# Attention with unnormalised probabilities as the stationary side of the value product

## What was changed

The probabilities are no longer multiplied by the reciprocal of their row sum, and the exponential no longer accumulates that sum. In the value product the turned probabilities become the stationary side (128 keys by 128 queries), and a head's values with a 65th column of ones the moving side, so that a head's result has queries on partitions and its row sum in column 64. VectorE takes the reciprocals of the two sums of a pair of heads and multiplies both results by them in one operation; TensorE transposes the 128x128 block of the pair, and VectorE splits that into high and low parts as before. The loops of TensorE and VectorE run one step longer. The probabilities' buffer moves, the ones are written once in each stage, and the semaphores of both stages become one set that counts on.

```diff
--- before.py
+++ after.py
@@ -376,11 +376,19 @@
                     for pair in range(HEADS // 2) for tc in range(t0 // P, T // P) for s in range(2)]
 
 
+        def seen(i):
+
+            return len(attention_units(0)) * i
+
         latent = arena[:, 0:4, :]
         conv_in = arena[:, 4:12, :]
         q_heads, k_heads = arena[:, 12:21, :], arena[:, 21:29, :]
-        values = arena[:, 29:33, :]
-        probs, probs_turned = arena[:, 33:36, :], arena[:, 36:40, :]
+        arena_row = arena.rearrange("p a t -> p (a t)")
+        VD1 = VD + 1
+        values = arena_row[:, 29 * T:29 * T + 4 * HEADS * VD1].rearrange("p (c h v) -> p c h v", c=4, h=HEADS)
+        probs, probs_turned = arena[:, 0:3, :], arena[:, 36:40, :]
+        attended_rows = arena[:, 42, :].rearrange("p (r f) -> p r f", r=4)
+        ROWS_BANK = 3
         latent_rms, latent_rinv = arena[:, 38:40, :], arena[:, 40:42, :]
         rope_parts, rope_tmp = [arena[:, 33, :], arena[:, 34, :]], arena[:, 42, :]
         SCORE_BANKS = (2, 4, 5)
@@ -393,7 +401,6 @@
         q_ml = arena[:, 6:8, :].rearrange("p a (b t) -> p (a b) t", b=2)
         k_ml, v_hg = arena[:, 8:12, :], arena[:, 16:20, :]
         V1 = P + 1
-        arena_row = arena.rearrange("p a t -> p (a t)")
         v_ml = arena_row[:, 38 * T:38 * T + 4 * MH * V1].rearrange("p (c h v) -> p c h v", c=4, h=MH)
         o_gate = arena[:, 20:22, :].rearrange("p a (b t) -> p (a b) t", b=2)
         g_gate = arena[:, 22:24, :].rearrange("p a (b t) -> p (a b) t", b=2)
@@ -889,37 +896,43 @@
                 pe.wait_ge(sem(f"key_moved{tag}"), HEADS)
                 pe.wait_ge(sem(f"query_moved{tag}"), head_moves(len(HEAD_STEPS), t0 == 0))
                 units = attention_units(t0)
-                for n in range(len(units) + 3):
+                for n in range(len(units) + 4):
                     if n < len(units):
                         hd, tc, keys = units[n]
                         if n >= 3:
-                            pe.wait_ge(sem(f"exp{tag}"), n - 2)
+                            pe.wait_ge(sem("exp"), seen(i) + n - 2)
                         nc.tensor.matmul(bank[SCORE_BANKS[n % 3]][:, 0:keys], q_heads[0:QK, hd, tc * P:(tc + 1) * P],
-                                         k_heads[0:QK, hd, 0:keys], start=True, stop=True).then_inc(sem(f"score{tag}"), 1)
+                                         k_heads[0:QK, hd, 0:keys], start=True, stop=True).then_inc(sem("score"), 1)
                     m = n - 2
                     if 0 <= m < len(units):
                         keys = units[m][2]
-                        pe.wait_ge(sem(f"prob{tag}"), m + 1)
+                        pe.wait_ge(sem("exp"), seen(i) + m + 1)
                         if m >= 2:
-                            pe.wait_ge(sem(f"prob_turned_moved{tag}"), m - 1)
+                            pe.wait_ge(sem("prob_turned_moved"), seen(i) + m - 1)
                         for c in range(keys // P):
                             last = nc.tensor.transpose(bank[6 + m % 2][:, c * P:(c + 1) * P],
                                                        probs[:, m % 3, c * P:(c + 1) * P], ident)
-                        last.then_inc(sem(f"prob_turned{tag}"), 1)
+                        last.then_inc(sem("prob_turned"), 1)
                     m = n - 3
                     if 0 <= m < len(units) and m % 2:
                         r, keys = m // 2, units[m][2]
-                        pe.wait_ge(sem(f"prob_turned_moved{tag}"), m + 1)
+                        pe.wait_ge(sem("prob_turned_moved"), seen(i) + m + 1)
                         if r >= 2:
-                            pe.wait_ge(sem(f"attended{tag}"), r - 1)
-                        for c in range(keys // P):
-                            for s in range(2):
-                                hd = units[m - 1 + s][0]
-                                last = nc.tensor.matmul(bank[r % 2][VD * s:VD * s + VD, 0:P], values[:, c, hd * VD:(hd + 1) * VD],
-                                                        probs_turned[:, (m - 1 + s) % 4, c * P:(c + 1) * P], start=c == 0,
-                                                        stop=c == keys // P - 1, skip_group_check=True)
-                        last.then_inc(sem(f"attend_sum{tag}"), 1)
-                pe.wait_ge(sem(f"attended{tag}"), len(units) // 2)
+                            pe.wait_ge(sem("normalised"), seen(i) // 2 + r - 1)
+                        for s in range(2):
+                            hd = units[m - 1 + s][0]
+                            for c in range(keys // P):
+                                last = nc.tensor.matmul(bank[r % 2][:, VD1 * s:VD1 * (s + 1)], probs_turned[:, (m - 1 + s) % 4, c * P:(c + 1) * P],
+                                                        values[:, c, hd, :], start=c == 0, stop=c == keys // P - 1, skip_group_check=True)
+                        last.then_inc(sem("attend_sum"), 1)
+                    m = n - 4
+                    if 0 <= m < len(units) and m % 2:
+                        r = m // 2
+                        pe.wait_ge(sem("normalised"), seen(i) // 2 + r + 1)
+                        if r >= 1:
+                            pe.wait_ge(sem("attended"), seen(i) // 2 + r)
+                        nc.tensor.transpose(bank[ROWS_BANK][:, 0:P], attended_rows[:, r % 4, :], ident).then_inc(sem("rows_turned"), 1)
+                pe.wait_ge(sem("attended"), seen(i) // 2 + len(units) // 2)
                 pe.wait_ge(sem("conv_out"), 4 * i + 4)
                 out_product(f"out{i}", tag, t0, f"norm3{i}")
 
@@ -1377,7 +1390,7 @@
                             nc.scalar.activation(q_heads[0:NOPE, 2 * j + s, t0:], acc[NOPE * s:NOPE * (s + 1), 0:T - t0],
                                                  ACT.Copy, scale=SCALE).then_inc(sem(f"query_moved{tag}"), 1)
                     else:
-                        nc.scalar.activation(values[:, j, :], acc[:, :], ACT.Copy).then_inc(sem(f"query_moved{tag}"), 1)
+                        nc.scalar.activation(values[:, j, :, 0:VD], acc[:, :].rearrange("p (h v) -> p h v", h=HEADS), ACT.Copy).then_inc(sem(f"query_moved{tag}"), 1)
                 convert(AT[f"out{i}", 0], 0)
                 if i == DEPTH - 1 and until is None:
                     act.wait_ge(sem("h_ready"), h_before(f"norm2{i}") + KC)
@@ -1391,20 +1404,19 @@
                         nc.scalar.activation(h_hi[:, 4 + c, t0:], squares[:, c, t0:], ACT.Copy).then_inc(sem("conv_high"), 1)
                     if n < len(units):
                         keys = units[n][2]
-                        act.wait_ge(sem(f"negmax{tag}"), n + 1)
+                        act.wait_ge(sem("negmax"), seen(i) + n + 1)
                         if n >= 3:
-                            act.wait_ge(sem(f"prob_turned{tag}"), n - 2)
+                            act.wait_ge(sem("prob_turned"), seen(i) + n - 2)
                         nc.scalar.activation(probs[:, n % 3, 0:keys], bank[SCORE_BANKS[n % 3]][:, 0:keys], ACT.Exp,
-                                             bias=small[:, n % 4:n % 4 + 1],
-                                             accum_out=small[:, 8 + n % 4:9 + n % 4]).then_inc(sem(f"exp{tag}"), 1)
+                                             bias=small[:, n % 4:n % 4 + 1]).then_inc(sem("exp"), 1)
                     m = n - 2
                     if m >= 0:
                         keys = units[m][2]
-                        act.wait_ge(sem(f"prob_turned{tag}"), m + 1)
+                        act.wait_ge(sem("prob_turned"), seen(i) + m + 1)
                         if m >= 4:
-                            act.wait_ge(sem(f"attend_sum{tag}"), (m - 4) // 2 + 1)
+                            act.wait_ge(sem("attend_sum"), seen(i) // 2 + (m - 4) // 2 + 1)
                         nc.scalar.activation(probs_turned[:, m % 4, 0:keys], bank[6 + m % 2][:, 0:keys], ACT.Copy)\
-                            .then_inc(sem(f"prob_turned_moved{tag}"), 1)
+                            .then_inc(sem("prob_turned_moved"), 1)
                 out_product(f"out{i}", f"norm3{i}", AT[f"up2{i}", 0])
 
             def gate_rows():
@@ -2035,30 +2047,32 @@
                                 .then_inc(sem(f"key_moved{tag}"), 1)
                         if j == 1:
                             rope(1)
+                            own.link(nc.vector.memset(values[:, :, :, VD:VD1], 1.0))
                 convert(AT[f"out{i}", 0], 0)
                 units = attention_units(t0)
-                for n in range(len(units) + 3):
+                for n in range(len(units) + 4):
                     if n < len(units):
                         keys = units[n][2]
-                        dve.wait_ge(sem(f"score{tag}"), n + 1)
+                        dve.wait_ge(sem("score"), seen(i) + n + 1)
                         nc.vector.tensor_reduce(small[:, n % 4:n % 4 + 1], bank[SCORE_BANKS[n % 3]][:, 0:keys],
-                                                axis=AX_X, op=ALU.max, negate=True).then_inc(sem(f"negmax{tag}"), 1)
```

(22 more changed lines are left out.)

## What the kernel has to compute

```python
def attend(q, k, v):
    s = jnp.einsum('bqhd,bkhd->bhqk', q, k, preferred_element_type=jnp.float32) * ATTN_SCALE
    p = jax.nn.softmax(s, axis=-1).astype(v.dtype)
    return jnp.einsum('bhqk,bkhd->bqhd', p, v)
...
    k_all = jnp.concatenate([k_c, k_l], axis=1)
    v_all = jnp.concatenate([v_c, v_l], axis=1)
    att_l = blocked_attend(q_l, k_all, v_all).reshape(b, l, MLA_OUT)
...
    out_l = jnp.concatenate([att_l, conv_l], axis=-1) @ w_out
```

## Baseline

| | |
|---|---|
| median of 3 runs | 2236.86 us (2235.47 to 2237.7) |
| span of the profiled execution (no other time was taken of it) | 2238.9 us |
| busy: TensorE matmul / weight load | 2144.9 us (96%) / 1806.1 us (81%) |
| busy: VectorE / ScalarE / GpSimd | 1507.4 us (67%) / 866.4 us (39%) / 127.7 us (6%) |
| first attention stage, 520.5 to 584.2 us | 63.7 us: TensorE 53.3, its loads 31.9, VectorE 48.2, ScalarE 38.0 busy |
| second attention stage, 1440.4 to 1479.3 us | 38.9 us: TensorE 34.2, its loads 19.9, VectorE 27.0, ScalarE 23.7 busy |

### Profiler output for the unedited kernel

The page is one execution under the profiler, slowest core; times in us unless marked ns, Lnnn a source line. Parts: engine busy times, 40 slices in busy tenths (PEclk is TensorE's granted clock), DMA queues, the critical chain, the costliest instruction groups (busy, mean ns, idle before and its releaser), DMA issues.

```text
span 2238.9 us, 29042 instructions
## 1 busy us (share of the span) xinstructions
PE 2144.9 (96%) x11464; PEld 1806.1 (81%) x11464; DVE 1507.4 (67%) x2610; ACT 866.4 (39%) x1464; POOL 127.7 (6%) x106
## 2 busy tenths in 40 slices
PE   5999999998999999999999999899999998889998
PEld 3888888874688888888888888679998888778888
DVE  2777778757577775656576556767556677658984
ACT  3422222425452222234322234455455355533233
POOL 1000000005000000000000000410010000010001
PEclk8999999999999999999999999999998999999999
DMA  6555555330135555535455553326554232024444
GB/s 260 179 188 192 200 175 212 114 106 36 57 123 194 192 188 199 193 126 178 163 199 196 186 187 105 122 95 226 179 195 146 95 113 95 1 96 152 156 146 148
DMA packets 61415, 342.11 MB, mean 153 GB/s; under 512 B 6624, under 2 KB 8672, under 8 KB 31584
## 3 DMA queue, kind: packets, MB, share of 16 engines
q1 hardware_dynamic: 60096, 338.56, 43.3%
q10 hardware_dynamic: 1184, 1.70, 0.2%
HBM read 339.19 MB, written 1.05 MB: 152 GB/s over the span
## 4 chain that ended last, share of the span: by engine, by line
PE 89%; DVE 7%; ACT 2%; issue 1%; DMA 1%; SPq 0%; ACTq 0%; DVEq 0%
PE bank L575 46%; PE bank L583 23%; PE bank L1089 7%; PE bank L649 3%; PE bank L660 1%; DVE w_lo L1649 1%; PE bank L897 1%; DMA raw<-stream 1%; PE bank L918 1%; ACT w_hi L1139 1%; DVE arena L2127 1%; PE bank L604 1%; DVE arena L2217 1%; PE bank L879 1%; DVE small L2044 1%
## 5 line engine op out<-in xcount | busy, mean ns | idle before, releaser
L1649 DVE TENSOR_TENSOR w_lo<-raw,w_hi 128x1024 fp32r<-128x1024 f32 (+1 forms) x389 | 469.1, 1206 | 509.0 <-ACT w_hi L1139 507.4
L1139 ACT ACTIVATE w_hi<-raw 128x1024 fp32r<-128x1024 f32 (+1 forms) x389 | 403.5, 1037 | 1011.9 <-PE bank L575 1001.5
L575 PE MATMUL bank<-hidden_hi,w_hi 128*128 128x512 f32 (+1 forms) x1392 | 492.1, 363 | 2.5 <-ACT w_hi L1139 2.5
L575 PE MATMUL bank<-hidden_lo,w_hi 128*128 128x512 f32 (+1 forms) x1392 | 491.9, 363 | 0.0
L575 PE MATMUL bank<-h_hi,w_hi 128*128 128x512 f32 (+1 forms) x1416 | 462.2, 343 | 6.2 <-ACT w_hi L1139 4.7
L575 PE MATMUL bank<-h_lo,w_hi 128*128 128x512 f32 (+1 forms) x1416 | 460.0, 342 | 0.0
L1682 DVE CUSTOM_DVE_ANT_0 scratch<-columns_raw,late,params 128x1024 f32<-128x1024 f32 x288 | 360.0, 1279 | 4.7 <-issue 4.4
L583 PE MATMUL bank<-hidden_hi,w_lo 128*128 128x512 f32 (+1 forms) x1392 | 308.7, 363 | 1.9 <-DVE w_lo L1649 1.9
L575 PEld LDWEIGHTS bank<-h_hi,w_hi 128*128 128x128 f32 x1416 | 270.2, 191 | 38.1 <-ACT w_hi L1139 4.0
L575 PEld LDWEIGHTS bank<-hidden_hi,w_hi 128*128 128x128 f32 x1392 | 263.4, 189 | 43.8 <-issue 2.9
L575 PEld LDWEIGHTS bank<-hidden_lo,w_hi 128*128 128x128 f32 x1392 | 263.3, 189 | 40.5
(11 more groups left out here) (300 smaller groups left out, 1999.8 us busy)
## 6 DMA issues: line engine op xcount, KB each, us to landing
raw<-stream SPq DMA_DIRECT2D x229, 1024.0 KB, 5.0
columns_raw<-columns_in SPq DMA_DIRECT2D x176, 512.0 KB, 3.7
x<-x_in SPq DMA_DIRECT2D x1, 2048.0 KB, 10.0
late<-cond_in SPq DMA_DIRECT2D x2, 1024.0 KB, 6.0
x<-ctx_in ACTq DMA_DIRECT2D x1, 1024.0 KB, 5.6
out<-x SPq DMA_DIRECT2D x2, 512.0 KB, 3.0
late<-consts_in ACTq DMA_DIRECT2D x1, 640.0 KB, 3.9
consts<-consts_in SPq DMA_DIRECT2D x1, 464.5 KB, 4.5
```

Of the source, the lines that this page charges most:

```text
L575: last = nc.tensor.matmul(acc, w_hi[:, buffer, kc, :], v(first_chunk + kc), start=start and kc == n == 0, stop=False)
L1139: nc.scalar.activation(w_hi[:, buffer, 0:chunks, :], raw[at % RING][:, 0:chunks, sub * P:(sub + 1) * P], ACT.Copy)\
L1649: nc.vector.tensor_tensor(w_lo[:, buffer, 0:chunks, :], raw[at % RING][:, 0:chunks, sub * P:(sub + 1) * P], w_hi[:, buffer, 0:chunks, :].b ...
```

## On the chip

The kernel now needs 0.56% more time.

| | before | changed |
|---|---|---|
| median | 2237.28 us (4 runs, 2235.47 to 2240.92) | 2252.19 us (4 runs, 2246.64 to 2254.22) |
| ratio of the two, 95% interval | | 1.0056 (1.0038 to 1.0074) |
| span of the profiled execution | 2238.9 us | 2251.2 us (its own time 2253.01 us) |

The kernel is slower by 0.56%, 15 us; the prediction was 2252. In a second set of executions the changed kernel took 2250.42 us against 2235.73, a ratio of 1.0067 (1.0041 to 1.0093); of the 11 executions of the kernel before in that set two, of 3984 and 6112 us, were slow and are left out.

The account below looks back on a forecast made before the run. Bound: a chain of waits inside each attention stage, no engine full, with a TensorE-bound weight stream around. Longer periods 14.6 us plus tails less starts 0.6 gave 15.2 us more: 2252 us, range 2244 to 2259.

Parts of the forecast that it names:

- The multiply is hidden: Attention stages, steady state: the multiply by the reciprocal ends before the copy the value product awaits; removing it buys almost nothing.
- Exp gets cheaper by 0.1 us: Exp in the attention period: without the running sum it costs what a copy costs, 0.69 to 0.59 us.
- Sixteen wide loads take 1.55 to 1.9 us: Value product, pair with 512 keys: sixteen 128x128 loads replace 0.85 us, adding 0.7 to 1.0 us, taken as 0.85.
- The tail gains 0.9 us a stage: End of each attention stage: a normalisation and a transpose are added, 0.9 us per stage.
- The start loses 0.6 us: Start of each attention stage: the multiply goes away, 0.6 us less per stage.
- The rival, that the wide loads hide behind other work: Value product stays at 0.85 us, time 2235 us; no separate chance, within 0.2% had 0.06, faster by over 0.2% 0.06.
- what a stage gains reaches the end: Both attention stages: the weight stream around them is TensorE-bound, so a stage's gain or loss shows fully in the total time.

## Afterwards

### Why the prediction was right

The kernel became slower by 15 us because the value product's stationary side became twice as wide. With the probabilities as stationary side each load is 128x128 instead of 128x64, the loads lie 0.111 us apart and set the pace of the product, and the product is on the chain that sets the period of the stage. At full clock the period of a pair with 512 keys in the second stage was 4.23 us before, 4.14 with the removal of multiply and running sum alone, and 4.90 in the changed kernel. With loads of half the width and everything else of the change kept it was 4.19, so 0.71 of the added 0.76 us is the loads' width. That kernel took 2233.75 us, 18 less than the changed kernel's 2252.19 (17 by the ratios to the kernel before); some 13.5 of these are the shorter periods.

- **"The multiply is hidden" held.** The prediction read that the transposes end before the copy which the value product awaits, so that the multiply ahead of them costs nothing in the steady state. With multiply, reciprocal and running sum taken out of the kernel before, and nothing else, it took 2232.79 us against 2236.61. The period fell from 4.23 to 4.14 us, and that is what the step from exp to the copy lost (0.68 to 0.59): for the multiply itself nothing is left.
- **"Exp gets cheaper by 0.1 us" held in size.** The copy starts 0.58 us after exp instead of 0.68. But the row of exp itself shows 0.69 us with and without the sum, where the prediction had 0.59; what went is the separate row of 0.19 us that read the sum out between exp and the copy.
- **"Sixteen wide loads take 1.55 to 1.9 us" held at its upper end.** They took 1.86 us instead of 0.85, and the scores behind them start 0.76 us later, where 0.85 was in the sum. With exp's gain the period with 512 keys grew by 0.67 us (4.23 to 4.90), where 0.75 was predicted. In the first stage a cycle of two pairs with 256 and two with 512 keys grew from 13.91 to 15.59 us, 1.68 where the terms give 2.16. Over both stages that makes about 12 us (four cycles of 1.68 and eight periods of 0.67) instead of 14.6.
- **"The tail gains 0.9 us a stage" held** as a length: 0.91 us in the second stage, and 0.93 less in the first when normalisation and transpose were taken out (3.64 to 2.71). Yet taking them out gave no time back (2254.56 us). The profiled execution of that kernel had half clock early in the first stage and from the last product of the second; that this is the reason for the median is not shown.
- **"The start loses 0.6 us" is not settled.** From the first scores to the first value product the second stage took 9.26 us before and 7.07 in the changed kernel, 2.2 less. With the removal alone it was 7.08, at full clock. The kernel before had some us of half clock in that stretch, so the part of the multiply is not separated from that of the clock.
- **The rival, that the wide loads hide behind other work, fell.** It gave 2235 us and a product that stays at 0.85. Halving the moving columns (33) and doubling them (130) both left the 16 loads at 1.86 us and the period at 4.90: the moving side is not what TensorE waits for, the loads are.

The cause was right; that the sum met the time to 0.2 us is luck. The profiled executions before and after differ by 12.3 us, their medians by 14.9, and part by part, in us, they do not follow the terms:

| stretches of both stages | before | changed | difference | in the sum |
|---|---|---|---|---|
| first scores to first value product | 8.29 + 9.26 | 5.24 + 7.07 | -5.2 | -1.2 |
| first to last value product, and from there to the output projection | 53.21 + 1.82 + 27.76 + 1.81 | 57.69 + 3.64 + 32.55 + 3.63 | +12.9 | 14.6 + 1.8 |
| all outside the two stages | 520.92 + 856.26 + 759.60 | 521.34 + 857.68 + 762.34 | +4.6 | 0 |

The last row is the time ahead of the first stage, between the two and behind the second. That what a stage gains reaches the end, as the prediction said, held: with the removal alone the two stages of the profiled execution were 7.5 us shorter and its span 7.1.

What the prediction did not have is half clock, and it lies on both sides. The kernel before had it at the start of each stage (granted 0.73 and 0.83 over 10 us there). Two profiled executions of the changed kernel ran the first microseconds of their output projections at 1.2 GHz, one 12 us of them and the other 9; the kernel before ran those at 2.4 GHz. Where 14 and 29 matmuls stand instead of 26 and 51, that is about 5.5 us of such an execution (12/26 of 6.0 us and 22/51 of 6.2). How much of the median is due to it stays open. With 130 moving columns the profiled execution had full clock there, but the median was 2250.76 against 2250.42 beside it, and the stretches at half clock elsewhere differ between executions of one kernel.

The Trainium skill, in "TensorE: Matmul & The Clock Gate", section "LDWEIGHTS (loading the stationary operand)", states that a load's time goes by its columns and not by its rows, and gives columns divided by 1.2 as nanoseconds, as an estimate from it 107 for 128 columns and 53 for 64. On the columns the traces agree within 10%, with 111 and 58 ns from load to load where one load follows another; the loads of the scores, with 96 rows and 128 columns, come 0.11 us apart as well. The Trainium skill's page "TensorEngine Tiling (Array Packing)", section "Key Properties", says that tiles of the array can load and multiply in parallel. This case agrees as far as it goes: before the change, with two heads in two halves of the columns, their loads start 0.007 us apart, and sixteen take 0.85 us against 1.01 where both used the same half.

### What to carry to other kernels

Before two operands of a matmul change places, count the columns of the loads on either side, not the multiplications: a product with a small moving side can be paced by its loads, here 0.111 us for 128 columns and 0.058 for 64, whether 33, 65 or 130 columns moved behind the wide ones. An operation that is busy on another engine is worth taking away only if it ends last at a wait; here 48 multiplies and reciprocals, with the running sums, came to 3.8 us. Read such a chain by the distances between starts in one steady period, and check the sum on an edit of a single width.

### What was not expected of the hardware

- Less work per load cost more time. With 33 instead of 65 moving columns behind the same loads the kernel took 2263.73 us, 11.5 more. In its profiled execution TensorE is shown as busy for 37.5 of 40 us at the end of the first attention stage, and granted 0.62 of its clock there; the changed kernel was granted 1.00 up to the end of that stage. With 130 columns no half clock stood behind either stage. Why the clock fell stays open: one execution of each kernel was profiled, two of the changed one. A matmul shown as busy does not promise the full clock.
- The executions of one kernel mostly spread by 5 to 10 us here (before: 2232.35 to 2242.42 in 19 runs), about the size of many effects that one wants to see. The period of a steady stretch at full clock repeated within 0.02 us.
